# Modulation-tile schedule of the deep projections, and the place of the late tail additions, in a two-part transformer stack on one core

### Which function is being tuned?

```python
# second kind, layer i (0..3)
mod = silu(c) @ ada_w[i] + ada_b[i]                 # 6 * 1024 values
sh1, sc1, g1, sh2, sc2, g2 = jnp.split(mod, 6, axis=-1)
h = modulate(rmsnorm(x, mix_norm_g[i]), sh1, sc1)   # h = rms(x) * (1 + sc) + sh
x = x + (1.0 + g1)[:, None, :] * mixer(h)           # gMLP, MLA, HGRN2, gMLP
h = modulate(rmsnorm(x, ffn_norm_g[i]), sh2, sc2)
x = x + (1.0 + g2)[:, None, :] * conv_ffn(h, ...)   # ... @ w_down: 2816 -> 1024
# at the end
return rmsnorm(x, final_g)
# the first kind ends each layer with swiglu: (silu(g) * u) @ w_out, 2816 -> 1024
```

### What was edited?

Three edits. The tiles of modulation that VectorE works off within a deep projection stay 12, but are dealt (5, 5, 2) over the three pairs where they were (3, 4, 5). The second half's additions of the tail are placed after scaling 7 of the first half where they were after scaling 5 (with ScalarE's squares of that half moved behind all eight shifts). In the final norm the multiplication of the second half by the gain (`gained(0, 6)`) is placed ahead of the first half's scalings.

```diff
-ADA_DOWN = (1, 1, 1, 1, 1, 2, 2, 2, 1)
+ADA_DOWN = (2, 2, 1, 2, 2, 1, 1, 1, 0)
...
                         if i == 0 and lin.kind == "F" and k == 3:
                             last_squares(1)
-                        if i == 0 and lin.kind == "S" and k == 5:
-                            last_squares(1)
-                    if i == 0 and shift is None:
+                    if i == 0 and (shift is None or lin.kind == "S"):
                         last_squares(1)
...
-                    if k == 5:
+                    if k == DK - 1:
                         fifth = banks[tail_places(lin.tail[1])[6]][:, 0:P]
                         dve.wait_ge(sem("mm_done"), lin.tail[1] + 2)
                         after(max(late))
...
+                if norm == "final":
+                    gained(0, DK - TAIL)
                 normalise(norm, gain, 0, late_part if lin.kind == "F" else late_tail)
                 if norm == "final":
-                    gained(0, DK - TAIL)
                     dve.wait_ge(sem("sq_done"), SQUARES[norm] + DK + TAIL)
                     gained(DK - TAIL, DK)
                 normalise(norm, gain, 1)
```

### What does the profiler show before the change?

How to read it: one execution, slowest core, us unless ns; L and a number is a source line. 1 busy time by engine, 2 the same in 40 slices (tenths; PEclk the granted TensorE clock), 3 DMA queues, 4 the chain that set the end, 5 groups by cost and what they waited for, 6 DMA issues and landing times.

```text
span 2290.2 us, 45386 instructions
## 1 busy us (share of the span) xinstructions
PE 2252.6 (98%) x17850; PEld 2020.5 (88%) x17850; DVE 1794.4 (78%) x3779; ACT 550.4 (24%) x1396; POOL 184.1 (8%) x296
## 2 busy tenths in 40 slices
PE   8999999999999999999999999999999999999998
PEld 4478999656799997999998799998799997999998
DVE  5866897678679887779987589978769987668885
ACT  2232110027221102213211432212432212213220
POOL 0000010100001010011100011000012100001100
PEclk9999999999999999999999999999999999999999
DMA  6434777751557776468966288673469874446752
GB/s 245 157 131 151 269 268 258 281 190 48 178 197 270 270 258 220 160 235 227 271 232 234 108 238 263 209 281 130 139 192 294 278 256 172 152 170 185 207 173 86
DMA packets 136449, 474.25 MB, mean 207 GB/s; under 512 B 15297, under 2 KB 17473, under 8 KB 135873
## 3 DMA queue, kind: packets, MB, share of 16 engines
q1 hardware_dynamic: 95136, 338.80, 42.1%
q0 software_dynamic: 41120, 132.73, 19.4%
HBM read 470.42 MB, written 1.05 MB: 206 GB/s over the span
## 4 chain that ended last, share of the span: by engine, by line
PE 87%; DVE 8%; issue 2%; DMA 2%; ACT 1%; DVEq 0%; ACTq 0%
PE pair L703 51%; PE bank L703 35%; DMA adat<-adaw_dram 1%; PE bank L1195 1%; ACT h L1718 1%; PE bank L1025 0%; DVE adat L2836 0%; DVE h L2224 0%; DVE arena L2381 0%; DVE arena L2387 0%; DVE arena L2383 0%; DVE arena L3033 0%; DVE rstd L2194 0%; DVE h L2203 0%; DVE arena L3073 0%
## 5 line engine op out<-in xcount | busy, mean ns | idle before, releaser
L703 PE MATMUL bank<-arena 128*128 128x128 f32 (+4 forms) x3500 | 405.8, 278 | 2.0 <-DVE arena L2669 0.9
L703 PEld LDWEIGHTS bank<-arena 128*128 128x128 f32 (+2 forms) x3500 | 385.8, 186 | 16.1 <-issue 7.0
L703 PE MATMUL pair<-arena 128*128 128x128 f32 (+7 forms) x4034 | 378.7, 265 | 2.9 <-DVE arena L2387 1.0
L703 PEld LDWEIGHTS pair<-arena 128*128 128x128 f32 (+5 forms) x4034 | 349.8, 171 | 32.1 <-issue 20.2
L703 PE MATMUL pair<-arena,ring 128*128 128x128 f32 (+1 forms) x2512 | 353.0, 296 | 3.8 <-issue 2.0
L703 PEld LDWEIGHTS pair<-arena,ring 128*128 128x128 f32 x2512 | 326.9, 192 | 20.0 <-issue 3.6
L703 PE MATMUL pair<-h,ring 128*128 128x128 f32 (+1 forms) x2048 | 294.4, 299 | 2.8 <-ACT h L1718 2.3
L703 PEld LDWEIGHTS pair<-h,ring 128*128 128x128 f32 x2048 | 269.9, 192 | 16.3 <-ACT h L1718 3.3
L703 PE MATMUL pair<-ring,h 128*128 128x512 f32 (+2 forms) x704 | 266.8, 534 | 3.3 <-issue 2.1
L2836 DVE CUSTOM_DVE_ANT_0 adat<-adat,crow,cols 128x1024 f32<-128x1024 f32 x192 | 243.7, 1277 | 26.1 <-DMA adat<-adaw_dram 26.1
L703 PE MATMUL bank<-arena,ring 128*128 128x128 f32 (+1 forms) x2056 | 251.7, 277 | 0.5 <-DVE arena L2440 0.3
(11 more groups left out here) (329 smaller groups left out, 2372.1 us busy)
## 6 DMA issues: line engine op xcount, KB each, us to landing
ring<-stream_dram SPq DMA_DIRECT2D x638, 512.0 KB, 5.1
adat<-adaw_dram POOLq DMA_DIRECT2D x192, 512.0 KB, 5.1
ring<-stream_dram POOLq DMA_DIRECT2D x80, 256.0 KB, 6.6
arena<-gmrows_dram POOLq DMA_DIRECT2D x1, 2560.0 KB, 10.6
arena<-gmrows_dram POOLq DMA_DIRECT2D x5, 512.0 KB, 8.0
arena<-cmpw_dram POOLq DMA_DIRECT2D x1, 2112.0 KB, 8.8
x<-x_in_dram SPq DMA_DIRECT2D x2, 512.0 KB, 4.5
arena<-mem_in_dram SPq DMA_DIRECT2D x1, 1024.0 KB, 9.2
```

Of the source, the lines that this page charges most:

```text
L703: return nc.tensor.matmul(out, lhsT, rhs, start=start, stop=stop)
```

### How fast was the old version?

| | before |
|---|---|
| median of 3 | 2293.64 us (2293.49 to 2294.03) |
| profiled execution | 2292.05 us, span 2290.2 us |
| TensorE matmul (PE) busy | 2252.6 us, 98% |
| VectorE (DVE) busy | 1794.4 us, 78% |
| ScalarE (ACT) busy | 550.4 us, 24% |
| GpSimd (POOL) busy | 184.1 us, 8% |
| mean granted TensorE clock | 0.999 |
| modulation tiles (L2836) | 192, mean 1277 ns, 243.7 us |
| DMA of a modulation tile | 512 KB, median 5.1 us from issue to landing |

### What did the forecast say?

TensorE, busy for 98% of the span, was taken as the bound, so only its gaps count. 14 us lost against 3.9 gained made 10 us slower: 2303.5 us, range 2297 to 2308.

### Faster or slower?

New time over old: 1.0111, so slower.

The changed kernel takes 2319.32 us (median of 4, 2318.29 to 2319.66) against 2293.56 us before (median of 4): ratio 1.0111, 95% interval 1.0098 to 1.0124. It is slower, by 25.8 us; the profiled executions differ by 26.9 us of span (2317.1 against 2290.2 us).

The account below looks back on a forecast made before the run.

Parts of the forecast that it names:

- That the dealing opens more than it closes, at the second and third pair's fourth product: Five projections' second and third pairs: sums of weights end after TensorE needs them; 14 us lost against 3.9 gained.
- How late in the second pair: Sums for the fourth product after the first pair: 0.6 us late in `cdown1`, 1.0 to 1.8 in the other four.
- How late in the third pair, and that the waits add up: Sums after the second pair: 1.1 us late in `cdown1`, 1.5 to 4.0 elsewhere, added to the second pair's waits.
- the reading that gives 16 us: Total of opened waits by each projection's own third pair; 12 us if every DMA lands as in `cdown1`.
- The clock: TensorE's granted clock behind its stops: the prediction has no term for it.
- the predicted 10 us: Whole kernel: net slowdown from 14 us lost and 3.9 us gained.
- The gain: Tails' waits for squares 3.7 us, final norm's reciprocal about 0.5, less about 0.3 before MLA: 3.9 us gained.
- The strongest way to the other side: First two pairs: fourth and fifth tiles' DMAs find quieter queues, sums are in time, only the gain is left: 2289.8 us.

### Why was the prediction right in direction and too small by more than half?

The main cause of the 25.8 us: with five modulation tiles worked off in the first pair of a deep projection, VectorE has the second pair's sums of weights ready too late, and TensorE stops for 2.6 to 4.4 us in each of five projections (17.4 us); its granted clock falls in the stop and stays low for a while behind it, which makes the next 88 matmuls 1.4 to 2.8 us longer (12.0 us). With the old dealing and all else as changed the kernel took 2294.12 us, ratio 1.0004 (0.9994 to 1.0013), so the rest of the change can't be told from no change, and the loss comes from the dealing.

**That the dealing opens more than it closes, at the second and third pair's fourth product: right.** A pair of output tiles is seven products of TensorE, and the fourth waits for four sums of weights that VectorE makes between its modulation tiles. The prediction set the start of the sums, the time they take and TensorE's 7.4 us to the fourth product against each other and found the sums late in all five projections. They were in all five second pairs, but in the third pair only in one.

**How late in the second pair: too small.** The prediction carried the 14.4 to 15.6 us that such sums took in the third pair before, with a wait of some 2 to 3 us for the fourth tile's DMA, over to the second pair, and had them 0.6 to 1.8 us late there, 5.9 us over the five. They took 16.15 to 17.74 us and stopped TensorE for 3.50, 3.76, 3.17, 2.56 and 4.42 us. (A small part is a reading: by TensorE's timeline before, the fourth product of `cdown1`'s second pair starts at 1493.44, where the prediction had 1493.6 from the chain of waits, so each lateness was read some 0.2 us too small.) The term that was mis-sized is the DMA: for the second pair's sums the fourth tile landed 7.5 to 9.1 us after its issue, where it took 5.7 to 6.8 us in the third pair before, and VectorE stood idle for 3.9 to 5.5 us in front of it. With a fourth buffer, so that this tile is fetched ahead, the kernel took 2298.90 us: 20.4 of the 25.8 us were gone, waits for sums down from 19.3 to 8.2 us. Why the same 512 KB landed later in one place than in the other isn't settled: in `cdown1` the DMA engines were busy for 92% of the 7.5 us (347 GB/s), and for all of the 5.8 us of the third pair before (406 GB/s).

**How late in the third pair, and that the waits add up: wrong for the changed kernel, where the slowed second pair hid it; right where the second pair doesn't stop or isn't slowed.** The prediction had 1.1 to 4.0 us there; the trace shows 0.84 us in one projection. With five tiles in the second pair only, the third pair stopped in all five, for 1.9 to 2.3 us, 10.1 us in all, as the prediction had it; with the second pair's stop filled with matmuls it stopped for 2.0 to 3.1 us. In the changed kernel the second pair, slowed by its lowered clock, gave VectorE the time: its 88 matmuls were 1.4 to 2.8 us longer, and in four of five projections the third pair's sums began 1.1 to 2.5 us earlier against the third pair than before (in `down0` 388.79 against 396.53, before 384.20 against 390.19); they also took 13.3 to 14.7 us only. Together 18.3 us of waits were opened, where 12 to 16 had been read. That this sum was low by little is luck: by the reading that gives 16 us, the second pair was read 11.5 us too small and the third some 9 us too large.

**The clock: left out.** The prediction put it at nothing, without a reason. In stops of 2.56 to 4.42 us the granted clock fell; behind the stop of `down0` it was 0.78 on the mean over 12.81 us. It has two levels, 1.2 and 2.4 GHz. By windows of 1 us there, the lower one (0.50) was reached 1.1 us before the stop ended and held for some 5.8 us of the matmuls behind it; these took 2.8 us more than the 9.99 us at the upper level. In the longest stop, 4.42 us, the clock fell earlier, 2.3 us before the end, and the matmuls behind it lost less, 2.2 us. That the idleness is the cause was shown by filling the stop with matmuls: the 88 behind it took 9.99 to 10.06 us in all five. The Trainium skill, "TensorE: Matmul & The Clock Gate", section "HAM oscillation — how this bites in real kernels", tells of the same pattern, a wait in a loop of matmuls after which the next ones run at the lower level, and charges half of the time spent there; this case's rows agree (2.8 of some 5.8 us). This term, 12.0 us, is what the predicted 10 us lacked most.

**The gain: 3.9 us read, 2.9 us measured (2.3 us of waits for squares, 0.6 us at the final reciprocal).** The five waits of TensorE for added squares in the tails of the deep projections, 3.7 us, went as forecast, since VectorE has but two tiles in the third pair; with the old dealing and the new placing they stayed, 4.3 us. In the final norm the reciprocal, no longer behind the multiplication by the gain, gave 0.6 us for a forecast 0.5. The one second-half sum forecast to lose 0.3 us by squares placed behind two more shifts (before MLA) lost 0.13 us. What was overlooked is that the same placing acts behind the gMLP layers' output, outside the deep projections: two new waits of 0.64 us, ahead of the feed-forward parts of layers 0 and 3.

**The strongest way to the other side**, quieter DMA queues in the first two pairs, which would have let the sums be in time, was the wrong way round for the second pair's sums. For the third pair's it held in part: there the fourth tile landed 4.7 to 6.1 us after its issue, and VectorE waited 1.0 to 2.5 us for it.

### What carries over to other kernels?

A schedule that an engine off the critical path can afford in one stage is priced by that stage's deadline and by the DMA traffic of its own moment: set start, duration and deadline against each other for each stage, and don't carry a DMA's latency from one stage to another, least of all when one more buffer decides whether it is waited for at all. When TensorE at full clock is made to stop for some microseconds, count what the clock takes behind the stop as a term of its own: here 12.0 us behind 17.4 us. And where several stops follow each other, a slow stage can hide the next one's lateness, so that taking away the first stop only moves it.

### What did the runs show of the hardware that was not expected?

- A stop doesn't lower the clock each time. The 88 matmuls took 9.99 to 10.06 us behind stops of up to 2.03 us in most places, but 11.69 us behind one each of 2.01, 2.18 and 2.29 us; 11.40 to 12.82 us behind stops of 2.56 to 4.42 us, but 10.06 us behind one of 3.08 us, in and behind which the granted clock stayed at 1.00. Without a stop of 0.3 us or more they took 9.99 to 10.06 us. What tells the cases apart the rows don't show.
- A longer stop isn't always followed by a larger loss: 88 matmuls took 12.20 us behind the stop of 4.42 us and 12.81 us behind one of 3.50 us. The clock had been at 0.50 for the last 2.3 us of the first stop and for the last 1.1 us of the second, where no matmul paid for it.
- A DMA of 512 KB took 5.1 us from issue to landing at the median of the kernel before, 5.7 to 6.8 us for the fourth tile of the third pair there, and in the changed kernel 7.5 to 9.1 us for the fourth tile in the first pair and 4.7 to 6.1 us in the second. In `cdown1` the DMA engines were busy for 92% of the 7.5 us, and for all of the 5.8 us of the third pair before.
